# A ring of twelve expert-row places and an earlier first unit of queries in a mixer and expert kernel

## What was changed

The ring gets twelve places. The two new ones come first: one on the weighted tokens of wave one (`pa0`), which are free once wave one's head values are done (`v_done` 2), the other on the decay table and the tables behind it. Small tiles that lay there move: `diag`, `fgain`, `sel_t` and `gmask` to the start of the region of the split probabilities, `h_own` to the place of `sel_t`, the routing scratch behind `A_PMR`. The memory that `fgain` and `gmask` take over makes SP and DVE wait for the last weighted tokens (`px_done` 9). `sel_t` is filled after `px_done` 4, on POOL, and not after `o_done`. In PE's order the early tokens of wave two are cut into halves, all queries of unit 0 stand together behind the first group of them, and the others fill the gaps between turning the queries and the key scores. ACT computes the norm of wave one ahead of wave two's gains. Two semaphores are merged into others.

```diff
-ROW_PLACES = ([A_R6 + 8192 * n for n in range(2)] + [A_R4 + 8192 * n for n in (2, 3, 0, 1)]
+A_TOP = A_GB + 1536
+ROW_PLACES = ([A_R7 + 8192, A_DEC] + [A_R6 + 8192 * n for n in range(2)] + [A_R4 + 8192 * n for n in (2, 3, 0, 1)]
               + [A_R3 + 8192 * n for n in range(4)])
-TOKEN_PLACES, VALUE_PLACES = 2, 6
+EARLY_PLACES, TOKEN_PLACES, VALUE_PLACES = 2, 4, 8
...
-            pool.wait_ge(o_done, WAVES)
+            pool.wait_ge(px_done, 4)
             for a in range(4):
...
                 if k % TOP8 == 0:
-                    pool.wait_ge(routed, 2 * u + k // TOP8 + 1)
-                if n < TOKEN_PLACES:
-                    pool.wait_ge(px_done, (5, 9)[n])
+                    pool.wait_ge(routed, 3 * u + (1, 3)[k // TOP8])
+                if n == 0:
+                    pool.wait_ge(v_done, 2)
+                if EARLY_PLACES <= n < TOKEN_PLACES:
+                    pool.wait_ge(px_done, (5, 9)[n - EARLY_PLACES])
                 if TOKEN_PLACES <= n < TOKEN_PLACES + 3:
                     pool.wait_ge(v_done, (3, 4, 6)[n - TOKEN_PLACES])
...
             keep_own(0)
             expert_query(0)
+            own_norm(0)
             gain_tokens(1, 0, pa_act)
             gain_tokens(1, 1, pa_act)
-            own_norm(0)
             gain_tokens(1, 2, pa_act)
...
                 dve.wait_ge(exp_ready, u + 1)
+                if u == 0:
+                    dve.wait_ge(px_done, 9)
...
-            early_tokens(0)
+            early_tokens(0, 1)
             turn_own(0)
-            early_tokens(1)
-            own_queries(0, range(4))
-            early_tokens(2)
-            own_queries(0, range(4, KD))
-            queries_turned(0)
-            early_tokens(3)
+            early_tokens(0, 0)
+            own_queries(0, range(KD))
+            join_squares(0)
+            early_tokens(1, 1)
+            turn_query(0, 0)
+            early_tokens(1, 0)
+            turn_query(0, 1)
+            key_scores(0, 0)
+            early_tokens(2, 1)
             key_scores(0, 1)
-            join_squares(0)
+            early_tokens(2, 0)
+            early_tokens(3, 1)
+            early_tokens(3, 0)
             for i in range(4):
                 late_tokens(i)
```

More of the change, by code:

```diff
@@ L198, in mixer_peer_kernel @@
         qx = place("qx", A_R7 + 33792, [P, 2, P])
-        hgd = [place(f"hgd{w}", A_R7 + 8192 + 8192 * w, [P, D]) for w in range(WAVES)]
-        gmask = place("gmask", A_R7 + 12288, [P, 2, TOPK, Q])
-        sel_t = place("sel_t", A_XO, [P, 4, P])
-        gain2 = place("gain2", A_RBC, [P, QUARTER])
[L204 to L228, removed]
+        hgd = [place(f"hgd{w}", at, [P, D]) for w, at in enumerate((A_R6 + 16384, A_R7 + 16384))]
+        diag = place("diag", A_R7, [P, DRING, Q])
+        fgain = place("fgain", A_R7 + 1024, [P, QUARTER])
+        sel_t = place("sel_t", A_R7 + 2048, [P, 4, P])
@@ new lines, in mixer_peer_kernel @@
+        gmask = place("gmask", A_R7 + 4096, [P, 2, TOPK, Q])
+        y_out = place("y_out", A_R7 + 24576, [P, WAVES, QUARTER])
+        h_own = place("h_own", A_XO, [P, WAVES, QUARTER])
+        gain2 = place("gain2", A_RBC, [P, QUARTER])
+        junk = place("junk", A_RBC + 1024, [P, QUARTER])
+        sc_rest = place("sc_rest", A_PMR, [P, 2, NKEY])
+        cand = place("cand", A_PMR + 1024, [P, TOPK, TOPK])
+        cand_rest = place("cand_rest", A_PMR + 2048, [P, TOPK * TOPK])
+        eq = place("eq", A_PMR + 3072, [P, 2, 2 * TOP8, TOPK], F16)
@@ new lines, in mixer_peer_kernel @@
+        pick = place("pick", A_PMR + 4096, [P, 2, 2 * TOP8, TOPK], F16)
+        eidx = place("eidx", A_PMR + 5120, [P, UNITS, TOPK], U32)
+        dist, expd, dots, acts, gates = (place(n, A_PMR + 5376 + 256 * i, [P, UNITS, TOPK])
+                                         for i, n in enumerate(("dist", "expd", "dots", "acts", "gates")))
+        topv = place("topv", A_TOP, [P, 2, TOPK])
+        topi = place("topi", A_TOP + 128, [P, 2, TOPK], U32)
+        topf = place("topf", A_TOP + 256, [P, 2, TOPK], F16)
@@ L229, in mixer_peer_kernel @@
+        tv = place("tv", A_TOP + 320, [P, TOPK])
+        ti = place("ti", A_TOP + 384, [P, TOPK], U32)
+        sel = place("sel", A_TOP + 448, [P, 2, TOP8])
+        tj = place("tj", A_TOP + 512, [P, 2, TOP8, 2], U32)
+        half_idx = place("half_idx", A_TOP + 640, [P, 2, 2], U32)
+        gsum = place("gsum", A_TOP + 656, [P, UNITS, 2])
         rows = [place(f"rows{n}", at, [P, 2, D]) for n, at in enumerate(ROW_PLACES)]
@@ L263, in mixer_peer_kernel @@
                              "wo_done"))
-        mv_ready, hrs_ready, hg_ready, h_ready, ht_done, ht_ready, joined, sel_ready, dup_done, dup_ready = (
-            sem(n) for n in ("mv_ready", "hrs_ready", "hg_ready", "h_ready", "ht_done", "ht_ready", "joined", "sel_ready", "dup_done", "dup_ready"))
+        mv_ready, hrs_ready, hg_ready, h_ready, ht_done, joined, sel_ready, dup_done, dup_ready = (
+            sem(n) for n in ("mv_ready", "hrs_ready", "hg_ready", "h_ready", "ht_done", "joined", "sel_ready", "dup_done", "dup_ready"))
         pq_done, pqr_ready, pqt_done, qx_ready, sc_done, sc_used = (
             sem(n) for n in ("pq_done", "pqr_ready", "pqt_done", "qx_ready", "sc_done", "sc_used"))
-        norm_ready, dist_ready, exp_ready, routed, dotted, gated, diag_ready, added, y_squared, y_joined, last_ready, out_ready = (
-            sem(n) for n in ("norm_ready", "dist_ready", "exp_ready", "routed", "dotted", "gated", "diag_ready", "added", "y_squared", "y_joined", "last_ready", "out_ready"))
+        norm_ready, exp_ready, routed, dotted, gated, diag_ready, added, y_squared, y_joined, last_ready, out_ready = (
+            sem(n) for n in ("norm_ready", "exp_ready", "routed", "dotted", "gated", "diag_ready", "added", "y_squared", "y_joined", "last_ready", "out_ready"))
         block = ctx.enter_context(nc.Block())
@@ L365, in _ @@
             sp.wait_ge(late_loaded, 32)
+            sp.wait_ge(px_done, 9)
             sp.dma_start(fgain[:, :], final_gain).then_inc(late_loaded, 16)
@@ L387, in _ @@
             ins.then_inc(sel_ready, 1)
-            pool.wait_ge(px_done, 4)
             nc.gpsimd.memset(pts[0][0:STRIPS, :].bitcast(F32), 0.0).then_inc(sel_ready, 1)
@@ L584, in keep_own @@
             def keep_own(w):
-                act.wait_ge(hg_ready, w + 1)
+                act.wait_ge(hg_ready, 2 * w + 1)
                 nc.scalar.activation(junk[:, :], ps[:, 5, 0:QUARTER], ACT.Square, scale=1.0 / 32, accum_out=squares[:, w:w + 1])
@@ L602, in exp_gates @@
             def exp_gates(u):
-                act.wait_ge(dist_ready, u + 1)
+                act.wait_ge(routed, 3 * u + 2)
                 w = WAVE_OF[u]
@@ L886, in turned_own @@
                 dve.wait_ge(ht_done, w + 1)
-                nc.vector.tensor_copy(hg_t[w][:, :], ps[:, 4, 2 * P:4 * P]).then_inc(ht_ready, 1)
+                nc.vector.tensor_copy(hg_t[w][:, :], ps[:, 4, 2 * P:4 * P]).then_inc(hg_ready, 1)
             iota = consts[:, C_IOTA:C_IOTA + TOPK]
@@ L927, in route_rest @@
                 step(nc.vector.max_index(ti[:, second], tv[:, second], cand_rest[:, :]))
-                nc.vector.tensor_tensor(dist[:, u, :], tv[:, :], tv[:, 0:1].broadcast_to([P, TOPK]), ALU.subtract).then_inc(dist_ready, 1)
+                nc.vector.tensor_tensor(dist[:, u, :], tv[:, :], tv[:, 0:1].broadcast_to([P, TOPK]), ALU.subtract).then_inc(routed, 1)
                 behind()
@@ L1234, in weighted_tokens, with early_tokens @@
                     ins.then_inc(px_done, 1)
[L1236 to L1247, removed]
+            def early_tokens(i, odd):
+                k, bank, at = 2 * i + odd, PX_BANK[1][i], odd * 2 * P
+                f = slice(k * P, (k + 1) * P)
+                if odd:
+                    nc.tensor.matmul(ps[:, bank, :], xs_h[0:STRIPS, f], both_pts[0:STRIPS, :], start=True, stop=False)
+                else:
+                    nc.tensor.matmul(ps[:, bank, at:at + 2 * P], xs_h[0:STRIPS, f], pts[1][0:STRIPS, :], start=False, stop=False)
+                for t in (1, 2):
+                    ins = nc.tensor.matmul(ps[:, bank, at:at + 2 * P], xr[:, t - 1, f], pt[1][:, t - 1, :], start=False, stop=False)
+                if k == KD - 2:
                     ins.then_inc(px_done, 1)
@@ L1297, in turn_own @@
             def turn_own(w):
-                pe.wait_ge(hg_ready, w + 1)
+                pe.wait_ge(hg_ready, 2 * w + 1)
                 for c in range(2):
@@ L1327, in own_queries @@
             def own_queries(u, ks):
-                pe.wait_ge(ht_ready, WAVE_OF[u] + 1)
+                pe.wait_ge(hg_ready, 2 * WAVE_OF[u] + 2)
                 if u:
```

## The program it belongs to

```python
def peer_ffn(x, w_query, sub_keys, w_down, w_up):
    ...
        q = (xb @ w_query).astype(F32).reshape(TB, PEER_HEADS, 2, PEER_QDIM // 2)
        s = jnp.einsum('thpd,pnd->thpn', q, sub_keys.astype(F32))
        s1, i1 = lax.top_k(s[:, :, 0], PEER_TOPK)
        s2, i2 = lax.top_k(s[:, :, 1], PEER_TOPK)
        cand = (s1[..., :, None] + s2[..., None, :]).reshape(TB, PEER_HEADS, PEER_TOPK * PEER_TOPK)
        cidx = (i1[..., :, None] * PEER_KEYS + i2[..., None, :]).reshape(TB, PEER_HEADS, PEER_TOPK * PEER_TOPK)
        top, sel = lax.top_k(cand, PEER_TOPK)
        eidx = jnp.take_along_axis(cidx, sel, axis=-1)
        gate = jax.nn.softmax(top, axis=-1)
        u = jnp.take(w_down, eidx, axis=0)
        act = jax.nn.gelu(jnp.einsum('thkd,td->thk', u, xb).astype(F32), approximate=False)
        vv = jnp.take(w_up, eidx, axis=0)
        return jnp.einsum('thk,thkd->td', (gate * act).astype(xb.dtype), vv)
```

## Where the time went without the edit

| | before |
|---|---|
| median of 3 runs | 331.05 us (330.74 to 331.42) |
| profiled execution | 330.99 us, span 329.2 us on the slowest core |
| spans of the eight cores | 326.6 to 329.2 us |
| PE busy | 209.4 us (64%) |
| DVE busy | 179.6 us (55%) |
| ACT busy | 107.7 us (33%) |
| POOL busy | 86.2 us (26%) |
| DMA | 104.25 MB, mean 317 GB/s |
| of it the gathers' queue | 67.11 MB, 60.5% of 16 engines' span |
| chain that ended last | DMA 46%, PE 35%, DVE 9% |

### Its profile

One profiled execution on the slowest core, in us unless ns is written; L12 is line 12 of the kernel. 1 busy time (PEld: TensorE's weight loads), 2 busy tenths in 40 slices (PEclk: granted clock), 3 DMA queues, 4 the chain that ended last, 5 costly groups with the idle time before them and its releaser, 6 DMA issues.

```text
span 329.2 us, 5475 instructions; the slowest of 8 cores (326.6 to 329.2 us)
## 1 busy us (share of the span) xinstructions
PE 209.4 (64%) x2198; PEld 128.2 (39%) x2198; DVE 179.6 (55%) x451; ACT 107.7 (33%) x292; POOL 86.2 (26%) x77
## 2 busy tenths in 40 slices
PE   7899989999999998835437523494233332342323
PEld 7899536967767865600105300071000000100001
DVE  2769986545430755399434496545955434434350
ACT  4667435422210322344421315222134122522123
POOL 0000000101000053364554324525244445451000
PEclk9999999999999999995555955579555555555555
DMA  6999999999999989999999999999999999999970
GB/s 167 331 309 341 344 305 340 338 330 338 312 322 350 313 232 299 336 340 336 345 331 345 336 339 342 341 318 338 328 340 343 336 343 340 342 339 340 326 251 18
DMA packets 21170, 104.25 MB, mean 317 GB/s; under 512 B 2488, under 2 KB 3640, under 8 KB 13208
## 3 DMA queue, kind: packets, MB, share of 16 engines
q0 software_dynamic: 9504, 67.11, 60.5%
q1 hardware_dynamic: 11496, 36.77, 34.1%
q10 hardware_dynamic: 144, 0.01, 0.0%
HBM read 103.63 MB, written 0.26 MB: 316 GB/s over the span
## 4 chain that ended last, share of the span: by engine, by line
DMA 46%; PE 35%; DVE 9%; ACT 3%; issue 3%; SPq 1%; POOL 1%; POOLq 1%; DVEq 0%
DMA rows<-in_w_experts,eidx 33%; DMA rows<-in_w_experts,half_idx 8%; PE ps L1032 6%; DVE rows L966 4%; DMA wb<-in_w_blocks 3%; PE ps L1061 3%; PE ps L1269 3%; DMA chunk_raw<-in_key_chunks 3%; PE ps L1232 3%; PE ps L1314 2%; PE ps L1293 2%; PE ps L1190 2%; PE ps L1255 2%; PE ps L1246 2%; PE ps L1368 2%
## 5 line engine op out<-in xcount | busy, mean ns | idle before, releaser
L1368 PE MATMUL ps<-rows,diag 128*32 128x256 f32 x512 | 62.6, 588 | 104.3 <-ACT diag L617 100.8
L966 DVE SCALAR_TENSOR_TENSOR rows<-rows,hgd 128x1024 f32<-128x1024 f32 x64 | 77.9, 1225 | 78.1 <-DMA rows<-in_w_experts,eidx 75.6
L406 POOL DMA_INDIRECT rows<-in_w_experts,eidx x62 | 77.7, 1253 | 125.5 <-PE ps L1368 84.4
L1368 PEld LDWEIGHTS ps<-rows,diag 128*32 128x32 f32 x512 | 12.9, 135 | 151.0 <-ACT diag L617 146.2
L612 ACT ACTIVATE acts<-dots,stat 128x1 f32<-128x1 f32 x64 | 18.9, 296 | 116.1 <-DVE rows L966 115.9
L617 ACT ACTIVATE diag<-gmask,acts 128x32 f32<-128x32 f32 x64 | 20.7, 323 | 2.1
L1314 PE MATMUL ps<-wb,hg_t 128*32 128x128 f32 x512 | 20.0, 323 | 0.3 <-issue 0.3
L1314 PEld LDWEIGHTS ps<-wb,hg_t 128*32 128x32 f32 x512 | 17.8, 133 | 3.4 <-issue 2.5
L381 POOL TENSOR_TENSOR decay<-decay,r_bc 128x288 f32<-128x288 f32 (+1 forms) x2 | 2.2, 1078 | 61.4 <-DMA decay<-in_decay 49.3
L899 DVE MAX8 topv<-ps 128x8 f32<-128x128 f32 x8 | 2.4, 298 | 15.5 <-PE ps L1325 15.4
L690 DVE TENSOR_TENSOR wk_l<-chunk_raw,wk_h 128x512 fp32r<-128x512 f32 x8 | 5.5, 689 | 8.3 <-ACT wk_h L431 8.3
(11 more groups left out here) (243 smaller groups left out, 399.5 us busy)
## 6 DMA issues: line engine op xcount, KB each, us to landing
wb<-in_w_blocks SPq DMA_DIRECT2D x52, 512.0 KB, 17.2
chunk_raw<-in_key_chunks SPq DMA_DIRECT2D x8, 400.0 KB, 9.4
xr<-in_x_rows SPq DMA_DIRECT2D x4, 512.0 KB, 13.6
xb_raw<-in_x_second SPq DMA_DIRECT2D x2, 512.0 KB, 13.5
rows<-in_w_experts,eidx POOLq DMA_INDIRECT x62, 26.3
rope<-in_rope SPq DMA_DIRECT2D x1, 544.0 KB, 13.1
decay<-in_decay SPq DMA_DIRECT2D x1, 416.0 KB, 10.7
wg<-in_w_gates SPq DMA_DIRECT2D x1, 256.0 KB, 11.8
```

The costliest lines, as they stand in the source:

```text
L406: nc.gpsimd.indirect_dma_start(out=rows[j][:, :, :].rearrange("p a d -> p (a d)"), out_offset=None, in_=w_experts, in_offset=bass.Indirect ...
L966: nc.vector.scalar_tensor_tensor(rows[j][:, 0, :], rows[j][:, 0, :], 1.0, hgd[w][:, :], ALU.mult, ALU.mult, accum_out=dots[:, u, k:k + 1]) ...
L1368: ins = nc.tensor.matmul(ps[tile32(a), w, 0:QUARTER], diag[:, n % DRING, :], rows[place_of(n)][:, 1, a * QUARTER:(a + 1) * QUARTER], start ...
```

## A guess before measuring

The prediction took the kernel as DMA-limited where the change acts. A 1.07 MB shortfall, 3.1 us at 340 GB/s, was counted nearly whole, with small gains set against a possible block wait: 328.0 us, range 326.3 to 330.0.

## On the chip

The kernel now needs 1.1% more time.

The changed kernel took 335.41 us (median of 9 runs), beside 331.46 us for the kernel before: a ratio of 1.0113, 95% interval 1.0095 to 1.0131. It is 1.1% slower, where a gain of 0.9% was forecast.

What follows compares the result with a forecast made beforehand.

Steps and rivals of the forecast that it cites:

- All queries run together and end some 4 us earlier: First unit's queries, now behind half a group of early tokens, end some 4 us earlier; indices come about 3 us earlier.
- possible wait of the earlier queries for their last weight blocks: In the first unit's queries: a possible loss from waiting for late weight blocks, given no size, set against small gains.
- two small gains: A little lost rate after 124 us, and a ring of twelve in the steady stretch; neither was given a size.
- strongest way to no gain: Queries reach PE before their blocks, indices come no earlier, scattered rows cause the low rate; time stays at 330.9 us.
- The 1 us that the prediction set aside for the early tokens between the turns and the key scores: Two halves of early tokens between query turns and key scores give back about 1 us of the queries' earlier end.
- Two more MB in flight fill the dip: Two gathers go out without waiting on wave two, so about two more MB are in flight until 124 us.
- the dip: Low DMA rate from 112 to 124 us, between last weight blocks and a full ring: 261, 265, 227 against 340 GB/s.
- A filled dip comes off the end almost one for one: Every byte must still be moved, so filling the low DMA rate at 112 to 124 us shortens the end almost equally.
- the 3.1 that were counted: DMA shortfall from 112 to 124 us, 1.07 MB, is 3.1 us at 340 GB/s, counted nearly whole as gain.
- in one place only: Over the 329.2 us span, DMA engines lack work only between the last weight blocks and a full ring of expert rows.
- If the wave-two chain slips too: If indices come no earlier and wave two's chain is also delayed, the time is 331.5 us instead of 330.9.
- Already at the DMA limit: Steady stretch from 240 to 280 us, at 340 GB/s, is at the DMA limit; ring depth itself brings almost nothing.

## Afterwards

### Why the prediction was wrong

**The main cause.** The new order puts all of the first unit's queries ahead of the weight blocks that they need. PE then waits for the DMA two to five times, 2.7 to 4.1 us in all, and behind these waits the granted clock falls from 2.4 to 1.2 GHz. The indices come later and not earlier, and the DMA engines, which have finished the weight blocks by then, stand idle until the first gather: 11 GB/s on the slowest core from 116 to 120 us. With the new order and the old ring of ten the kernel took 334.83 us, as long as the changed kernel (334.76), beside 330.73 before; with the ring of twelve and the old order it took 331.02. With the first unit reading only weight blocks that had landed, so that neither the waits nor the low clock occur, ring and order unchanged, it was faster than before: 329.42 us beside 331.85, measured together.

**"All queries run together and end some 4 us earlier."** This is the step that failed. The early start was right: on core 4 the queries begin at 98.3 us. Their end is set by the loads: on average over the cores it came at 106.9 us, and at 106.1 before. The prediction named a "possible wait of the earlier queries for their last weight blocks", but it set it off against two small gains without a size; and its strongest way to no gain, queries that reach PE before their blocks, was priced at no loss at all (330.9 us), or 331.5. The trace of before had the size. These are its DMA issues of the last 16 blocks (core 7), and the page's line with the median time from issue to landing (the last number, us):

```profile
76.42 23.78 SPq L312 DMA_DIRECT2D wb<-in_w_blocks  x16
```

```profile
wb<-in_w_blocks SPq DMA_DIRECT2D x52, 512.0 KB, 17.2
```

The sixteen issues take 1.49 us each. The first unit's eight blocks are the first half, so the last of them is issued by 88.3 us and lands, by the median, near 105.5 us (an estimate; the median is over all 52 blocks). That is where the old order's queries ended (105.8), and where the last wait of the changed kernel ended (105.57). So no order of PE could end the queries much earlier. The old interleaving with early tokens was hardly a delay: it filled the time in which the blocks land.

**The clock.** The prediction did not have it at all. It is the larger part: with two useless matmuls ahead of each late block, the waits filled and everything else as in the changed kernel, the clock stayed at 2.4 GHz from 102 to 112 us on all eight cores and the kernel took 332.03 us. So 2.7 of the 4.0 us go with the clock, and 1.3 are left for the order itself (first gathers on average at 115.7 us, and 114.9 before); on the average core at full clock it is 1.3 of 2.4 us. The 1 us that the prediction set aside for the early tokens between the turns and the key scores was not far off: with the clock kept, the queries ended 0.2 us later than before and the first gathers left 0.8 us later, so it took about 0.6. One core of the changed kernel waited 2.8 us and yet kept its clock; it issued its first gather at 114.68 us and spanned 325.8 us, where a core of the same execution that lost it issued at 120.04 and spanned 332.8. The Trainium skill, "TensorE: Matmul & The Clock Gate", section "HAM oscillation — how this bites in real kernels", describes a kernel whose bursts of matmuls are shorter than the DMA waits between them, so that each burst starts at the low clock. There one wait of some 3 to 5 us follows each burst of 2 us. The trace agrees in kind, with shorter times: bursts of 0.4 to 0.65 us, waits of 0.8 to 1.1 us, clock at 0.50 afterwards. What makes the one core keep its clock is not shown by these runs; another core waited no longer, 2.7 us, and lost it.

**"Two more MB in flight fill the dip."** Wrong too. With the ring of twelve and the old order the second gather left 1.4 to 1.5 us after the first, and not 2.3, and eight were out by 124 to 127 us; the rate in the dip stayed the same (means of 232, 270 and 304 GB/s from 116 to 128 us, and 246, 269 and 299 before) and so did the time (331.02 beside 330.73 us). In the old order, what sets the dip is when the first gather leaves, and not how many can follow it. Behind the later first gather of the new order the two places did help: a core at full clock spanned 330.2 us with them and 331.2 without, though the slowest cores, which set the time, took the same.

**"A filled dip comes off the end almost one for one."** Right in its direction, sized somewhat too high. When the queries read only blocks that had landed, six cores had first gathers at 110.6 to 111.2 us, which is the early start that was predicted. The rate from 112 to 116 us was 339 GB/s on one of them. By 136 us these six had moved 1.09 MB more than the cores of before, where the prediction counted 1.07 (the two profiles are from different sessions); but by 200 us it was 0.73 MB, and by 312 us 0.81, or 2.4 us at 340 GB/s. So a part of the lead is lost again later, in stretches where the rate falls below that of before. The cores at full clock spanned 326.1 us on average over all runs, and 328.5 in the kernel before: 2.4 us of the 3.1 that were counted. The slowest core took 2.4 us less by the medians and 2.0 by the ratio (329.42 beside 331.85, ratio 0.9941, interval 0.9916 to 0.9966). So the mechanism held, and its condition did not. That the DMA engines were short of work "in one place only" was too strong: the page's slices of 8.2 us for the kernel before have 305 GB/s from 41 to 49 us and 318 from 214 to 222 as well, which this change does not touch.

**"If the wave-two chain slips too."** It slipped: PE began wave two's late weighted tokens at 115.0 to 117.2 us, and at 109.2 to 110.2 before. After 136 us the changed kernel's DMA rates are no lower than before, so no cost of that is seen beyond the hole itself.

**The steady stretch.** "Already at the DMA limit" was right: DMA share 0.99, 344 GB/s from 240 to 280 us, and 340 before. The Trainium skill, "DMA: Bandwidth & Descriptors", section "Where 436 GB/s comes from", puts the HBM side of one core at about 358 GB/s. The trace agrees for this stretch of 40 us, which lies just under that; single windows of 4 us lie above it, up to 408 GB/s on one core.

### What to carry to other kernels

Before work is moved forward on an engine, find out when its data lands: add the time of its last load's issue and the time from issue to landing. The work cannot end before that, however early the engine gets to it. Several short waits for DMA on TensorE may cost more in the clock behind them than in the waiting, so keep other matmuls between the ones that wait, as the old order did on all but one of the profiled cores at full clock. When a DMA queue runs dry between two phases, look first at whether the first transfer of the next phase is issued before the last one of the old phase lands; here that filled the dip, and two more buffers behind a first transfer that came as before did not.

### What the runs showed of the hardware

Two to five waits, most of them 0.5 to 1.2 us long and 2.7 to 4.1 us in all, with bursts of matmuls between them, were enough to bring the granted clock to 1.2 GHz on 15 of 16 cores (two profiles of the changed kernel). By the clocks of the windows it stayed there for between 3 and 10 us. The sixteenth core waited 2.8 us in the same way and kept it. In the old order with the ring of twelve, one core lost it behind two waits of 0.55 and 1.16 us. Two matmuls of 128x256 ahead of each late block, 1.13 us on PE, kept it on all eight cores.

When the weight blocks end before the gathers have taken over, the gathers take more than ten microseconds to reach their full rate, even when the first four are issued 1.2 to 1.4 us apart: with the ring of twelve and the old order core 7 moved 209 GB/s from 116 to 120 us and 237 from 120 to 124, with two to eight gathers issued, and about 340 in the steady stretch; the mean of its eight cores reached 323 GB/s from 128 to 132 us and 340 from 132 to 136. Gathers that began while the weight blocks were still loading showed no such ramp (334, 329 and 319 GB/s from 112 to 124 us, mean of six cores). Why the rate stays low there was not tried.
